# Four pairs of projection blocks by seven products each, and a new order of the work behind them

### What is the reference?

```python
def _branches(hp, attn, p):                       # hp = h @ w_in
    conv = _conv_module(hp[..., CONV_OFF:FOUR_OFF], p)   # s0 s1 a0 a1: 31 taps, layernorm, w_pw
    four = _fourier(hp[..., FOUR_OFF:SGU_OFF], p)        # f0 f1: fft2, w_fourier
    sgu = _spatial_gating(hp[..., SGU_OFF:GATE_OFF], p)  # u0 u1 and v: layernorm, w_s
    y = jnp.concatenate([attn, conv, four, sgu], axis=-1) * jax.nn.silu(hp[..., GATE_OFF:])  # g0..g7
    return y @ p["w_out"]

def second_block(x, mem, ...):                    # one layer
    x = x + hybrid_mixer(rmsnorm(x, ...), ...)    # three kinds of attention, one with a top-k
    x = x + memory_attention(rmsnorm(x, ...), rmsnorm(mem, ...), ...)
    x = x + conv_ffn(rmsnorm(x, ...), ...)
    return rmsnorm(x, norm_final)
```

### What was edited?

The pairs (f0, f1), (g2, g3), (g4, g5) and (g6, g7) of each layer are made over the first two chunks by Strassen's seven products in Winograd's form: input features and tokens are halved, GpSimd forms four sums of weights per pair, VectorE four sums of tokens once per layer (t3 overwrites half of the normed tokens, and GpSimd restores it before u0), and VectorE joins the products between convolution taps, at steps of a table. A pair's context chunk is made as before. ScalarE copies the first product out and applies the activations behind the joins.

The reordering: the Fourier features come between the norm sums of the convolution; the point-wise projection (`pw`) follows the Fourier products; the spatial products of a chunk start among the `v` projections, and the last ones lie behind the first product of the output projection; sixteen modulation tiles move from f0 to g7 of the first layer, eight to its u0, u1 and Fourier projections and eight to s0 to a1 of the second layer; the memory attention's value products come up to two steps later, one at a time; two counts of the top-k ranking move from steps 40 and 51 to 48 and 50.

```diff
-RANKED_AT = {34: 2, 36: 3, 38: 4, 40: 5, 51: 6, 54: 7}
+RANKED_AT = {34: 2, 36: 3, 38: 4, 48: 5, 50: 6, 54: 7}
...
+IN_PAIRS = ((("f0", "f1"), 7), (("g2", "g3"), 11), (("g4", "g5"), 13), (("g6", "g7"), 15))
+JOINED_AT = ({5: ((0, 0),), 8: ((1, 0),), 14: ((0, 1),), 16: ((1, 1),), 22: ((0, 2),), 25: ((1, 2),), 30: ((0, 3), (1, 3))},
+             {3: ((0, 0),), 7: ((1, 0),), 12: ((0, 1),), 15: ((1, 1),), 19: ((0, 2),), 23: ((1, 2),), 28: ((0, 3),),
+              30: ((1, 3),)})
...
-            for i, key in enumerate(("s0", "a0", "s1", "a1", "f0", "f1")):
+            for i, key in enumerate(("s0", "a0", "s1", "a1")):
                 w_in(3 + i, key)
-            for g in range(2, 8):
-                w_in(9 + g, f"g{g}")
...
+            def in_pair(p):
...
+                def product_in(name, ps, first, stationary, moving, needed):
+                    for k in range(4):
+                        for key_k in needed(k):
+                            e.wait_ge(*at(key_k))
+                        ins = mm(ps[:, 0:512], stationary(k), moving(k), start=(first and k == 0), stop=(k == 3),
+                                 skip_group_check=not first)
+                    ins.then_inc(*e.step((l, "in", p, name)))
+
+                if l == 0:
+                    for i, key in enumerate(keys):
+                        block_chunk((l, key), w[i], 2, CHUNKS[2], h_of, KD, (l, key, "ev", 2), no_keys, no_keys)
+                a = psum.take(e, (l, "in a", p), (l, "in c11", p))
+                product_in("p1", a, True, lambda k: w[0][:, k, :], lambda k: H[:, k, 0:512], lambda k: [])
+                c = psum.take(e, (l, "in c", p), (l, "in c21", p))
+                product_in("p7", c, True, lambda k: s3[:, k, :], lambda k: in_tokens(3, k),
+                           lambda k: [(l, "in s", p, 3), (l, "in t", 3, k)])
...  (p5 into d, p6 into b)
+                e.wait_ge(*at((l, "in p1 ev", p)))
+                product_in("p2", a, False, lambda k: w[0][:, 4 + k, :], lambda k: H[:, 4 + k, 0:512], lambda k: [])
+                e.wait_ge(*at((l, "in u3", p)))
+                product_in("p4", c, False, lambda k: w[1][:, 4 + k, :], lambda k: in_tokens(4, k), lambda k: [(l, "in t", 4, k)])
+                e.wait_ge(*at((l, "in c22", p)))
+                product_in("p3", d, False, lambda k: w[0][:, 4 + k, :], lambda k: H[:, 4 + k, 512:1024],
+                           lambda k: [(l, "in s", p, 4)])
+
+            for p in range(4):
+                in_pair(p)
...
+            def join_first(p):
+
+                u2, u3 = in_out(p, 0, 1), in_out(p, 1, 1)
+                a, b, c, d = [psum.at((l, f"in {x}", p))[:, 0:512] for x in "abcd"]
+                e.wait_ge(*at((l, "in p1 ev", p)))
+                e.wait_ge(*at((l, "in", p, "p6")))
+                v.tensor_tensor(u2, b, u2, ALU.add).then_inc(*e.step((l, "in u2", p)))
+                e.wait_ge(*at((l, "in u2", p)))
+                v.tensor_tensor(u3, c, u2, ALU.add).then_inc(*e.step((l, "in u3", p)))
+                e.wait_ge(*at((l, "in u3", p)))
+                v.tensor_tensor(u3, d, u3, ALU.add).then_inc(*e.step((l, "in c22", p)))
...  (join_rest: after p4 and p3, two additions, into c21 and c12)
                 if j == 15:
                     fold()
+                for rest, p in JOINED_AT[l].get(j, ()):
+                    (join_rest if rest else join_first)(p)
...
-            norm((l, "cn"), oc, lambda k, t0, tn: cv[:, k, t0:t0 + tn], 2, lambda c, k: [(l, "centre", c, k)], eps_ln,
-                 spans=tuple((ccol(c), CHUNKS[c][1]) for c in range(3)))
+            norm((l, "cn"), oc, lambda k, t0, tn: cv[:, k, t0:t0 + tn], 2, lambda c, k: [(l, "centre", c, k)], eps_ln,
+                 spans=tuple((ccol(c), CHUNKS[c][1]) for c in range(3)), between=turned_features)
...
+                if t == 6:
+                    spatial_products(0)
+            if l == 0:
+                spatial_products(1)
...
-            seven_run(l, range(3), context if l == 0 else None, context if l == 0 else None)
+            seven_run(l, range(3), context if l == 0 else None, context if l == 0 else None,
+                      lambda: spatial_products(len(own) - 1))
...
             if u >= 2:
                 mem_turn(*us[u - 2])
+            for b in range(2):
+                mem_product(u - 3 - b, b)
```

More of the change, by code:

```diff
@@ L533, in sel, with in_tokens, in_out @@
         return view(SEL_AT[t], (t + 1) * P)
+    def in_tokens(i, k):
+        if i == 3:
+            return H[:, k, 512:1024]
+        return view((YT0, YT0 + 2048, None, RR0)[i - 1] + 512 * k, 512)
+    def in_out(p, i, c):
+        return (fm if p == 0 else Y)[:, (2 * p if p else 0) + i, 512 * c:512 * c + 512]
     def vec(name, i=0, n=1):
@@ L651, in seven_product, with seven_first, tile @@
             ins.then_inc(*e.step((st, "seven", p, name)))
[L653 to L657, removed]
+        def seven_first(st, p, then=None):
+            def tile(i):
+                return ring.take(e, seven_name(st), seven_index(st, p) + i, 256 * seven_half(st),
+                                 (st, "seven", p, "p3")).rearrange("p (k m) -> p k m", m=P)
+            w = sevens[st, p] = [tile(0)]
             a = psum.take(e, (st, "a", p), (st, "c11", p))
@@ L660, in seven_first @@
                           lambda k: seven_keys(st, 0, k))
+            if then:
+                then()
+            w.append(tile(1))
         def seven_second(st, p):
@@ L693, in seven_rest, with seven_run @@
                           lambda k: [(st, "s", p, 3)] + seven_keys(st, 1, h + k))
-        def seven_run(st, pairs, between=None, middle=None):
-            seven_first(st, pairs[0])
+        def seven_run(st, pairs, between=None, middle=None, then=None):
+            seven_first(st, pairs[0], then)
             if not middle:
@@ L847, in h_key, with w_in @@
                 return [(l, "h", c, k)]
-            def w_in(b, key, chunks=own, readers=None, pool="all", behind=None):
-                linear((l, key), f"w_in{l}", b, h_of, KD, chunks, readers or (lambda c: (l, key, "ev", c)), no_keys, h_key,
+            def w_in(b, key, chunks=own, readers=None, pool="all", behind=None, each=h_key):
+                linear((l, key), f"w_in{l}", b, h_of, KD, chunks, readers or (lambda c: (l, key, "ev", c)), no_keys, each,
                        pool, behind)
@@ L853, in w_in @@
                     ada(*tile)
-                if key == "g7":
+                if l and key == "a1":
                     turn_rows()
@@ L915, in first_block, with features @@
                      lambda k: [(l, "conv", k)])
-            norm_sums((l, "cn"), oc, 2)
-            for t in range(4):
+            def features(t):
                 ps = psum.take(e, (l, "ft", t), (l, "yt", t))
@@ L925, in first_block @@
                 ins.then_inc(*e.step((l, "ft mm", t)))
[L926 to L938, removed]
+            for c in oc:
+                if c < 2:
+                    features(2 * c)
+                    features(2 * c + 1)
+                if c == 1:
+                    ps = psum.take(e, (l, "ft mid"), (l, "yt mid"))
+                    for b in range(2):
+                        ins = mm(ps[0:1, b * P:(b + 1) * P], fm[:, b, 512:513], cd[:, 0:P], start=True, stop=True)
+                    ins.then_inc(*e.step((l, "ft mid mm")))
+                if c == 2:
+                    for t in range(8, nt):
+                        ps = psum.take(e, (l, "ft", t), (l, "yt", t))
+                        for b in range(2):
+                            e.wait_ge(*at((l, f"f{b}", "ev", c_of(t))))
+                            ins = mm(ps[:, b * 256:(b + 1) * 256], fm[:, b, t * P:(t + 1) * P], cd, start=True, stop=True)
+                        ins.then_inc(*e.step((l, "ft mm", t)))
+                norm_sums((l, "cn"), (c,), 2)
             parts = [[psum.take(e, (l, "half", s, b), (l, "sum read", b) if s else (l, "even part", b)) for b in range(2)]
@@ L950, in first_block @@
             e.wait_ge(*at((l, "yt mid")))
+            e.wait_ge(*at((l, "gate vectors")))
             for b in range(2):
@@ L969, in first_block, with h_again @@
                     ins.then_inc(*e.step((l, "mix mm", t)))
-            w_in(17, "u0")
-            w_in(18, "u1")
+            for b in range(2):
+                linear((l, "pw", b), f"w_pw{l}", b, lambda k, t0, tn: cv[:, k, ccol(c_of(t0 // P)):ccol(c_of(t0 // P)) + tn],
+                       2, own, lambda c: (l, "y", 2 + b, c), lambda c: [(l, "csilu", k, c) for k in range(2)])
+            def h_again(c, k):
+                return [(l, "h", c, k)] + ([(l, "back", k)] if c == 1 and k < 4 else [])
+            w_in(17, "u0", each=h_again)
+            w_in(18, "u1", each=h_again)
             for b in range(2):
@@ L975, in first_block, with spatial_products @@
                        lambda c: (l, "y", 4 + b, c), lambda c: [(l, "mix ev", c, k) for k in range(2)] + ([(l, "middle ev")] if c == 1 else []))
```

(157 more changed lines are left out.)

47 lines of the change are left out of this document (35 added, 12 removed).

### What did one profiled run look like?

The page is one execution under the profiler, slowest core; times in us unless marked ns, Lnnn a source line. Parts: engine busy times, 40 slices in busy tenths (PEclk is TensorE's granted clock), DMA queues, the critical chain, the costliest instruction groups (busy, mean ns, idle before and its releaser), DMA issues.

```text
span 3473.8 us, 31418 instructions
## 1 busy us (share of the span) xinstructions
PE 3348.2 (96%) x12282; PEld 1769.3 (51%) x12282; DVE 1724.7 (50%) x3118; ACT 988.2 (28%) x2063; POOL 200.3 (6%) x203
## 2 busy tenths in 40 slices
PE   7999999999999999999999999999999999999997
PEld 3466555565456444543565655664444444444443
DVE  2166192143266361551465674744346656555556
ACT  4354111101354011122477777331211000000001
POOL 0000000020000000200000000000110011201120
PEclk9999999999999999999999999999999999999999
DMA  5100121130000101111101102211001101111012
GB/s 215 60 1 13 59 91 64 50 117 28 29 13 13 35 27 55 43 34 49 40 22 37 38 24 85 73 49 49 25 25 37 49 31 55 37 43 55 30 43 73
DMA packets 53073, 166.28 MB, mean 48 GB/s; under 512 B 5648, under 2 KB 10256, under 8 KB 52253
## 3 DMA queue, kind: packets, MB, share of 16 engines
q1 hardware_dynamic: 48058, 148.37, 12.2%
q10 hardware_dynamic: 4868, 15.91, 1.3%
HBM read 160.01 MB, written 11.32 MB: 49 GB/s over the span
## 4 chain that ended last, share of the span: by engine, by line
PE 87%; DVE 7%; ACT 3%; issue 1%; SPq 1%; DMA 1%; POOL 1%; DVEq 0%; ACTq 0%; POOLq 0%
PE ps L616 25%; PE ps L649 15%; PE ps L1338 14%; PE ps L1099 6%; PE ps L777 4%; PE ps L1111 3%; PE ps L800 2%; PE ps L789 2%; PE ps L981 2%; PE ps L1178 1%; PE ps L1189 1%; PE ps L1123 1%; PE ps L1083 1%; PE ps L1206 1%; PE ps L754 1%
## 5 line engine op out<-in xcount | busy, mean ns | idle before, releaser
L616 PE MATMUL ps<-sb 128*128 128x512 f32 (+1 forms) x2320 | 916.1, 554 | 13.2 <-ACT sb L1677 6.7
L1397 ACT ACTIVATE sb<-ps 128x512 f32<-128x512 f32 (+10 forms) x713 | 359.0, 518 | 1526.9 <-PE ps L616 432.1
L616 PEld LDWEIGHTS ps<-sb 128*128 128x128 f32 x2320 | 442.3, 192 | 479.8 <-issue 455.1
L649 PE MATMUL ps<-sb 128*128 128x512 f32 x1232 | 532.3, 593 | 3.5 <-ACT sb L1397 1.9
L1338 PE MATMUL ps<-sb 128*128 128x512 f32 x1232 | 532.1, 594 | 3.7 <-DVE sb L2775 3.7
L1338 PEld LDWEIGHTS ps<-sb 128*128 128x128 f32 x1232 | 234.5, 191 | 300.3 <-issue 293.2
L649 PEld LDWEIGHTS ps<-sb 128*128 128x128 f32 x1232 | 233.4, 190 | 298.3 <-issue 289.9
L1099 PE MATMUL ps<-sb 128*128 128x512 f32 x512 | 232.0, 599 | 2.5 <-DMA sb<-in_w_in 2.5
L2282 DVE SCALAR_TENSOR_TENSOR sb<-sb 128x1310 f32<-128x1310 f32 (+1 forms) x120 | 161.7, 1427 | 0.0
L1877 ACT ACTIVATE sb<-sb 128x384 int8<-128x384 f32 (+2 forms) x160 | 152.3, 953 | 20.9 <-DVE sb L2590 14.6
L777 PE MATMUL ps<-sb 96*128 96x512 f32 (+1 forms) x400 | 154.7, 521 | 1.6 <-DVE sb L2118 1.6
(11 more groups left out here) (274 smaller groups left out, 3409.1 us busy)
## 6 DMA issues: line engine op xcount, KB each, us to landing
sb<-in_w_in SPq DMA_DIRECT2D x77, 512.0 KB, 3.3
sb<-in_w_ada SPq DMA_DIRECT2D x48, 512.0 KB, 4.4
sb<-in_w_up SPq DMA_DIRECT2D x44, 512.0 KB, 3.4
sb<-in_w_down SPq DMA_DIRECT2D x40, 256.0 KB, 2.8
sb<-in_w_out SPq DMA_DIRECT2D x16, 512.0 KB, 3.5
sb<-in_w_mkv SPq DMA_DIRECT2D x16, 512.0 KB, 3.3
rows_dram<-vec_dram ACTq DMA_DIRECT2D x1, 6906.0 KB
sb<-rows_dram ACTq DMA_DIRECT2D x6, 1024.0 KB, 5.1
```

The source lines that it names most:

```text
L616: ins = mm(ps[:, 0:tn], w[:, k, :], src(k, t0, tn), start=(k == 0), stop=(k == nk - 1))
L649: ins = mm(ps[:, 0:512], stationary(k), moving(k), start=(first and k == 0), stop=(k == h - 1), skip_group_check=not first)
L1397: return act(out, in_, func, scale=scale)
```

### What were the times without the change?

| what | value |
|---|---|
| median of 3 runs | 3476.09 us |
| profiled execution, its time and its span | 3475.59 us, 3473.8 us |
| TensorE busy | 3348.2 us, 96% of the span |
| VectorE busy | 1724.7 us, 50% |
| ScalarE busy | 988.2 us, 28% |
| GpSimd busy | 200.3 us, 6% |
| mean granted clock of TensorE | 0.989 |
| TensorE's share of the chain that ended last | 87% |
| matrix products of the helper of most projections (line 616) | 916.1 us |
| products of the seven-product helper for token pairs (line 649) | 532.3 us |
| convolution taps on VectorE (line 2282), 120 after the first of each block | 161.7 us |

### What happened to the run time?

New time over old: 0.9893, so faster.

The changed kernel took 3438.07 us, the median of 4 runs (3436.84 to 3443.49), against 3478.48 us of the kernel before in the same series; the ratio is 0.9893, 95% interval 0.9881 to 0.9906. That is 40 us less by the medians, and 1.1% by the ratio. The two profiled executions differ as much: 3473.8 us of span before, 3433.9 us after, which is the shortest of the changed kernel's four runs.

The account below looks back on a forecast made before the run. TensorE was taken as the bound where the change acts. Seven products save 27.5 us, 22 us after late joins; the order wins 12 us and 2 us more: 3476 - 36 = 3440 us, range 3424 to 3459 us.

Parts of the forecast that it names:

- The work that seven products save: Pairs of blocks, both layers: 28 products in place of 32 save TensorE 3.4 us per pair, 27.5 us for eight.
- What the joins take back: Later pairs' first joins come 0.5 to 2.5 us late: 3 to 4 us lost in second layer, 1 to 2 in first.
- What the order wins: Behind the projections and in the memory attention: about half of 23 us of TensorE's idle time, 12 us, and 2 us elsewhere.
- the gate and the search: At the gate and in the search, the reordering was expected to win 2 us more.
- The path to a slower kernel: 16 joins each two tap steps (about 5 us) late: TensorE loses 80 us, wins 36, about 3520 us; chance of slower 0.04.

### Why was the prediction right on the total and wrong on its two halves?

The forecast was 3440 us, 36 us less, and the kernel took 3438 us, 40 us less. The direction and the total were right. The split behind them was not: it gave 22 us to the seven products and 14 us to the new order. The main cause of the gain is the new order: with the pairs made block by block as before and the order kept, the time was 31.7 us under that of the kernel before (3445.9 against 3477.6 us, medians of one series; by the two profiled spans, 3447.9 against 3473.8 us, it was 25.9 us). The seven products add 8 us by medians and 14 us by spans. So one half was put 8 to 14 us too high and the other 12 to 18 us too low, and that the total came within 2 us was luck.

**The work that seven products save: right.** Four products of 0.86 us for each of eight pairs make 27.5 us, and TensorE's busy time fell by 27.6 us.

**What the joins take back: too small.** Joins are VectorE's additions that put the products together; they stand among the taps of the convolution. The prediction took 4 to 6 us off, with a tap of 1024 columns at the 1.28 us of the kernel before, and put GpSimd's sums of weights, which run beside the taps, at nothing. In the changed kernel the same taps took 1.47 us in the mean, and those of 1310 columns 1.76 in place of 1.58 us. So VectorE, which was thought to have room, was busy for 102.3 of 105.1 us in the second layer's pairs and became what sets their end. With the sums of weights cut to 32 of their 512 columns and the rest left out, the taps went back to 1.31 and 1.57 us, the pairs took 96.2 in place of 105.1 us and 123.9 in place of 127.1 us, and the kernel took 3424.7 us. That shows the cause: 12 us of the 27.5 are lost because GpSimd's sums hold up VectorE's taps. Another 3.3 us are waits in front of the first pair of each layer, told below, and about 12 us come through as shorter stretches.

**Where the lost time shows: as waits for joins, but these are only its place.** With the joins moved one or two taps earlier in the second layer, TensorE waited 1.5 us for them in place of 6.4 us and then 6.9 us for the last tap; the kernel took 3438.3 us, no less. The prediction had treated the waits as a matter of timing between taps; it was a matter of VectorE's total.

**What the order wins: too small.** The prediction said that the order can only win TensorE's idle time, gave half of the idle time in the memory attention and behind the projections, and 2 us for the gate and the search together. The memory attention went from 98.8 to 90.5 us: TensorE had waited eight times there for VectorE's copies, 8.7 us, and now waits once, 0.6 us; with the old places put back the eight waits of 8.7 us are there again. From the start of the second layer's output projection to the end of the search, where the ranking is, the time went from 878.7 to 872.0 us, 6.7 us, which the prediction had hardly counted: it did not look at what TensorE waits for there. In the search these waits fell from 12.7 to 6.8 us, those for ScalarE from 7.5 to 4.0 and those for VectorE from 5.2 to 2.8. With the ranking and the memory attention put back the kernel took 3455.0 us, 17 us more than with them. The remaining part of the order's gain, 10.9 us of the 25.9 of span, lies in the first block. Most of it is behind the second layer's projections, where the stretch was 131.1 us before (1302.00 to 1433.05 us) and 123.9 us with the order alone. Of these 7.2 us only 4.8 were idle time; TensorE's busy time fell too, from 122.1 to 119.7 us, at a granted clock of 0.95 and then 0.97. Which of the moves in the first block brought how much was not tried.

**The path to a slower kernel** needed joins that miss their place by two taps each; the longest wait for a join was 3.6 us, and five of them came to 9.1 us.

One cost was in no term. In the changed kernel TensorE waits 2.6 us in front of the first pair of the first layer and 0.7 us in the second. The profile names no releaser, but the trace points to a load: a weight tile landed at 442.34 us, TensorE started at 442.43 us, and GpSimd's first sum, which reads both weight tiles of the pair, at 442.47 us. In the second layer a tile landed at 1176.48 us and TensorE started at 1176.57 us. A pair takes both its weight tiles at the start, where a block took one, and the kernel with single blocks has no such wait at that place. No run changed the load, so this is read from the trace and not shown by an experiment.

### What carries over to other kernels?

When work is moved to an engine that was idle, price its neighbours again: the durations of the taps, read from a trace in which GpSimd stood still, held here only beside a GpSimd that stood still. Room is also counted against the new end, not the old one. In the second layer's pairs VectorE was busy for 74.5 of 110.0 us, 35 us of room on paper. TensorE's work fell by 14 us, which left 22. VectorE's new work, joins above all, took 16 of these and would have fitted (90.1 of 96.2 us with the small sums); the 12 us by which its taps were held up did not. And a wait that moves when an instruction is moved, while the stretch stays as long, says that the sum of an engine's work is the bound, not its order.

### What was not expected of the hardware?

VectorE and GpSimd hold each other up here, single instructions at a time and not by a general slowing. A VectorE tap reads two tensors from SBUF, and so does a sum of weights on GpSimd. These are the 60 taps of 1024 columns (least, median and greatest ns, then first and last start) with the order alone, where GpSimd stood still beside them, in the changed kernel, and with the sums of weights cut to 32 columns:

```profile
L2351 DVE SCALAR_TENSOR_TENSOR sb<-sb x60: 1271/1277/1283, 1188.2 to 1261.6; 128x1024 f32<-128x1024 f32 x60
...
L2437 DVE SCALAR_TENSOR_TENSOR sb<-sb x60: 1269/1277/2290, 1180.0 to 1279.4; 128x1024 f32<-128x1024 f32 x60
...
L2437 DVE SCALAR_TENSOR_TENSOR sb<-sb x60: 1273/1277/2284, 1173.5 to 1266.0; 128x1024 f32<-128x1024 f32 x60
```

So the mean of 1467 ns is not a tap that runs slower. In the changed kernel 47 of the 60 took 1.27 to 1.28 us, two took 1.47 us, and 11 took 2.28 to 2.29 us, 1.0 us longer. The 39 beside which GpSimd did nothing are all among the 47. In the first layer, with 1310 columns, 48 taps took 1.57 to 1.58 us, ten took 2.58 to 2.59 us, and two lay between. The joins, which read one operand from PSUM and one from SBUF, were not held up: all 40 took 0.67 to 0.69 us, 17 of them beside a sum. GpSimd's own sums are longer as well, in the second layer's pairs of the changed kernel:

```profile
L3042 POOL TENSOR_TENSOR sb<-sb 128x512 f32<-128x512 f32 x4 | 8.3, 2075 | 47.9 <-PE ps L942 47.9
L3036 POOL TENSOR_TENSOR sb<-sb 128x512 f32<-128x512 f32 x4 | 8.0, 1994 | 0.3
```

Sums of this shape took about 1.26 to 1.53 us in the kernel before. The Trainium skill, "GPSIMD Engine Reference", section 1, Specifications, says that GpSimd shares its SBUF interfaces with VectorE, with contention for VectorE instructions that have two SBUF inputs. The trace agrees: the taps, which have two, took 1467 against 1277 ns in the mean, and the joins, which have one, kept their 0.69 us. The run with the small sums agrees too, with 1311 ns.

In that run GpSimd's sums of 32 columns are still recorded at 0.63 to 1.29 us by the mean of each of the four, and GpSimd as busy for 20.7 us of the second layer's stretch. About 7 us of this is the restoring of the normed tokens, which kept its 512 columns, and the two taps of 2.28 us lie beside it. Beside the sums of 32 columns no tap was longer. What VectorE felt followed the columns that GpSimd moved, not the length of its records.

A wait of TensorE can cost more than its own length. In the changed kernel the 16 records behind the 3.6 us wait for the last joins took 8.84 us, where 16 behind a wait of 1.5 us took 7.14 us in the first layer. Of the rows by stretch below the second is the stretch of those 16, with a granted clock of 0.80, so a part of it ran at 1.2 in place of 2.4 GHz; the first is from before the wait. Ahead of them stands the timeline's line.

```profile
1273.01 8.84 PE L942 MATMUL ps<-sb 128*128 128x512 f32 x16 [3.62 <-DVE sb L2406]
```

```profile
1245.00:1269.00 24.00, 23.92 (x56) 10.55 (x56) 23.93 (x20) 2.38 (x4) 6.66 (x4) 1.00 0.13 44
1273.01:1281.68 8.67, 8.67 (x16) 3.73 (x17) 8.67 (x6) 0.63 (x1) 7.59 (x4) 0.80 0.00 0
```
